# A new order of weight and modulation transfers, and four heads of the second token tile projected earlier

### What is the reference?

```python
def first_block(x, ...):
    t = attention(x, a_w_in, a_w_out, rel_bias)        # 8 heads of 128, bias by relative position
    h = layer_norm(ALPHA * x + t, ln_g[0, 0], ln_b[0, 0])
    f = moe_ffn(h, ...)                                # 32 experts, top 4, 12 MB of weights each
    return layer_norm(ALPHA * h + f, ln_g[0, 1], ln_b[0, 1])

def second_block(x, c, w_mod, b_mod, ...):
    c_act = silu(c)
    for i in range(2):
        mod = einsum('bd,dm->bm', c_act, w_mod[i]) + b_mod[i]
        sh_a, sc_a, gt_a, sh_f, sc_f, gt_f = split(mod, 6)
        h = modulate(rmsnorm(x, g_mix_pre[i]), sh_a, sc_a)
        o = (stick_breaking_attention if i == 0 else forgetting_attention)(h @ w_qkv[i])
        x = x + gt_a * rmsnorm(o @ w_o[i], g_mix_post[i])
        h = modulate(rmsnorm(x, g_ffn_pre[i]), sh_f, sc_f)
        x = x + gt_f * rmsnorm(gated_ffn(h), g_ffn_post[i])
    return x
```

### Which lines change?

In both paired attentions the weights of the second and third pair are issued ahead of the modulation rows that stood between them, and those of the fourth ahead of two sets of rows. In the first attention heads 0 to 3 of the second token tile are projected after six heads of the first tile, ahead of turning the last probabilities, and the end projects only heads 4 to 7; a new semaphore lets the first pair of expert 0 load once they are done. The flip of the bias tiles comes after the first scores, and ScalarE issues the bias transfer ahead of the high part of the tokens.

```diff
--- before.py
+++ after.py
@@ -296,6 +296,7 @@
         bgu_turned = sem("bgu_turned")
         stack_ready = sem("stack_ready")
         y_half = sem("y_half")
+        wo_half_used = sem("wo_half_used")
         xn_half = sem("xn_half")
         lgp_ready = sem("lgp_ready")
         gate_sum_ready = sem("gate_sum_ready")
@@ -433,15 +434,17 @@
                 if p == 1:
                     sp.wait_ge(xt_turned, 12)
                 pair_weights(p, 1, (1,))
-                mod_rows(p, 1)
                 sp.wait_ge(qkv_done, NG * p + 1)
                 sp.wait_ge(xlo_ready, p + 1)
                 pair_weights(p, 1, (2,))
                 part_used(p, 1)
-                mod_rows(p, 2, [lambda c=c: pair_weights(p, 2, (c,)) for c in range(3)])
-                mod_rows(p, 3, [] if p else [lambda n=n: out_weights(p, n) for n in range(2)])
+                pair_weights(p, 2)
+                mod_rows(p, 1)
+                mod_rows(p, 2)
                 part_used(p, 3)
-                mod_rows(p, 4, [lambda c=c: pair_weights(p, 3, (c,)) for c in range(3)])
+                pair_weights(p, 3)
+                mod_rows(p, 3)
+                mod_rows(p, 4, [] if p else [lambda n=n: out_weights(p, n) for n in range(2)])
                 mod_rows(p, 5, [] if p else [lambda n=n: out_weights(p, n) for n in range(2, 4)])
                 if p == 0:
                     part_used(0, 5)
@@ -557,11 +560,12 @@
             expert_pair(0, 3, 6)
             expert_pair(0, 4, 8)
             sp.dma_start(b_dn_rows, a["moe_b_down"][0]).then_inc(b_dn_loaded, 16)
+            sp.wait_ge(wo_half_used, 1)
+            expert_pair(0, 0, 0)
             sp.wait_ge(y_done, 1)
             sp.dma_start(b_gu_rows, a["moe_b_gate_up"][0]).then_inc(b_gu_loaded, 16)
             sp.wait_ge(y_done, 2)
-            for q in range(2):
-                expert_pair(0, q, 2 * q)
+            expert_pair(0, 1, 2)
             ahead_slots(3, 1)
             sp.wait_ge(xn_ready, TT)
             ahead_slots(4, 1)
@@ -851,9 +855,10 @@
                     turn_gate_sums()
                 if p == 0 and first:
                     turn_vectors()
-                    flip_bias()
                 scores(p, g, first)
                 turn_v(p, g, s)
+                if p == 0 and first:
+                    flip_bias()
                 if not first:
                     values(p, g - 1, 1 - s)
             def attention(p):
@@ -869,6 +874,10 @@
                         for s in range(2):
                             step(p, i * 2 + s, i, s, False)
                 project_part(p, 0, 0, NG - 2)
+                if p == 0:
+                    pe.wait_ge(max_ready, NG)
+                    pe.wait_ge(v_evac, NG)
+                    project_part(0, 1, 0, 4).then_inc(wo_half_used, 1)
                 if p == 1:
                     decay_sums(NG - 1)
                 else:
@@ -921,9 +930,9 @@
                 project_part(p, 0, NG - 1, NG).then_inc(y_done, 1)
                 if p == 0:
                     for n in range(2):
-                        for k in range(KD):
+                        for k in range(4, KD):
                             last = mm(bank(2 + n), OT[:, k, P:T], wo_r[:, k, n * HALF:(n + 1) * HALF],
-                                      start=(k == 0), stop=(k == KD - 1))
+                                      start=False, stop=(k == KD - 1))
                         last.then_inc(y_done if n else y_half, 1)
                     return
                 project_part(p, 1, 0, NG).then_inc(y_done, 1)
@@ -1405,10 +1414,10 @@
                     fn(gate_sums[n], banks(2 * n, D), ACT.Copy).then_inc(gate_sum_ready, 1)
 
             columns(0)
-            tokens_high(0)
             act.wait_ge(bias_written, 16)
             act.dma_start(bias_tiles, bass.AP(tensor=bias_d.tensor, offset=0, ap=[[1, P], [384, 8], [1, T]]))\
                .then_inc(bias_loaded, 16)
+            tokens_high(0)
             act.wait_ge(cond_loaded, 16)
             fn(cc[:, :], cc[:, :], ACT.Silu).then_inc(silu_ready, 1)
             attention(0)
```

### Where does the old version spend its time?

One profiled execution on the slowest core, in us unless ns is written; L12 is line 12 of the kernel. 1 busy time (PEld: TensorE's weight loads), 2 busy tenths in 40 slices (PEclk: granted clock), 3 DMA queues, 4 the chain that ended last, 5 costly groups with the idle time before them and its releaser, 6 DMA issues.

```text
span 1829.2 us, 24602 instructions
## 1 busy us (share of the span) xinstructions
PE 1735.0 (95%) x9364; PEld 1044.9 (57%) x9364; DVE 852.0 (47%) x1444; ACT 506.2 (28%) x735; POOL 22.0 (1%) x68
## 2 busy tenths in 40 slices
PE   7799999999999999999999997899999989989997
PEld 5775333333333333333333335785999978759997
DVE  3663332232232231313223135663999758657675
ACT  3431111111111111111111114674443355443342
POOL 1000000000000000000000001000000000000000
PEclk9897999999999999999999998999999989999999
DMA  7798899999999999999999996774788359626662
GB/s 226 263 335 343 346 427 427 428 428 429 429 429 427 429 429 428 427 429 429 428 428 429 428 413 233 234 236 157 251 275 278 103 166 305 219 74 191 193 185 69
DMA packets 199554, 585.51 MB, mean 320 GB/s; under 512 B 10828, under 2 KB 151444, under 8 KB 174516
## 3 DMA queue, kind: packets, MB, share of 16 engines
q1 hardware_dynamic: 196416, 583.58, 82.6%
q10 hardware_dynamic: 3092, 1.30, 0.3%
HBM read 583.78 MB, written 1.08 MB: 320 GB/s over the span
## 4 chain that ended last, share of the span: by engine, by line
issue 98%; POOL 1%; POOLq 0%; DVE 0%; DVEq 0%
POOL stats L641 1%; POOLq L640 0%; DVE x_rows L1778 0%; POOLq L613 0%; DVE ps L1776 0%; DVEq L1777 0%; POOL mask_causal L614 0%; POOL mask_strict L614 0%; POOL identb L614 0%; POOL uinc L614 0%; POOL ustrict L614 0%; POOL ltri L614 0%; POOL flip L614 0%; POOLq L635 0%; POOL scratch L636 0%
## 5 line engine op out<-in xcount | busy, mean ns | idle before, releaser
L1900 DVE TENSOR_TENSOR scratch<-ps,scratch 128x512 f32<-128x512 f32 x32 | 22.1, 692 | 643.1 <-PE ps L1119 643.1
L1107 PE MATMUL ps<-big,scratch 128*64 128x512 f32 x1360 | 300.2, 594 | 13.2 <-DMA big<-in_moe_w_gate_up 12.4
L947 PE MATMUL ps<-x_split,w_split 128*128 128x256 f32 x1344 | 243.6, 283 | 0.0
L1107 PEld LDWEIGHTS ps<-big,scratch 128*64 128x64 f32 x1360 | 95.8, 137 | 212.7 <-issue 182.8
L947 PEld LDWEIGHTS ps<-x_split,w_split 128*128 128x128 f32 x1344 | 212.2, 192 | 3.6 <-DVE w_split L1546 0.5
L950 PE MATMUL ps<-x_split,w_split 128*128 128x256 f32 x672 | 190.2, 283 | 0.0
L720 PE MATMUL ps<-x_split,w_split 128*128 128x256 f32 x528 | 156.3, 296 | 2.2 <-DVE w_split L1551 2.2
L1107 PE MATMUL ps<-weights_and_columns,scratch 128*64 128x512 f32 x688 | 152.3, 594 | 5.0 <-DMA weights_and_columns<-in_moe_w_gate_up 5.0
L1136 PE MATMUL ps<-big,scratch 128*64 128x512 f32 x704 | 156.6, 597 | 0.0
L1435 ACT ACTIVATE scratch<-ps 128x1024 f32<-128x1024 f32 x32 | 32.8, 1024 | 434.9 <-PE ps L1107 434.9
L722 PE MATMUL ps<-x_split,w_split 128*128 128x256 f32 x528 | 150.7, 285 | 0.0
(11 more groups left out here) (340 smaller groups left out, 2119.4 us busy)
## 6 DMA issues: line engine op xcount, KB each, us to landing
big<-in_moe_w_gate_up SPq DMA_DIRECT2D x85, 2048.0 KB, 31.1
big<-in_moe_w_down SPq DMA_DIRECT2D x44, 2048.0 KB, 31.6
weights_and_columns<-in_moe_w_gate_up SPq DMA_DIRECT2D x41, 2048.0 KB, 29.8
weights_and_columns<-in_moe_w_down SPq DMA_DIRECT2D x20, 2048.0 KB, 34.1
scratch<-in_w_mod SPq DMA_DIRECT2D x56, 512.0 KB, 5.1
weights_and_columns<-in_w_ffn_gate SPq DMA_DIRECT2D x44, 512.0 KB, 4.1
weights_and_columns<-in_w_ffn_up SPq DMA_DIRECT2D x44, 512.0 KB, 5.4
weights_and_columns<-in_w_ffn_down SPq DMA_DIRECT2D x44, 512.0 KB, 5.5
```

Source lines behind the costliest of these rows:

```text
L947: mm(bank(4 + 2 * s + c, T), hi[:, c, k, :].bitcast(F32R), xs[:, k, part, :].bitcast(F32R), start=(k == 0 and part == 0), stop=False, skip ...
L1107: last = mm(bank(n, HALF, slice(CAP * c, CAP * (c + 1))), xeT[:, k, :], w[k][:, c * D + n * HALF:c * D + (n + 1) * HALF], start=(k == 0), ...
```

### What were the times without the change?

| | |
|---|---|
| time, median of 3 | 1831.66 us (1827.39 to 1831.91) |
| profiled execution: its time, its span | 1830.91 us, 1829.2 us |
| TensorE matmul busy over the span | 1735.0 us (95%) |
| VectorE, ScalarE busy | 852.0 us (47%), 506.2 us (28%) |
| transfers | 585.51 MB, mean 320 GB/s |
| DMA share from 20 to 40 and from 40 to 60 us | 0.51, 0.40 |
| DMA share from 60 to 80 and from 80 to 100 us | 1.00 and 0.98, at 342 GB/s |
| from 800 to 1000 us (experts) | PE busy 191.33 us, DMA share 1.01, 429 GB/s |
| second token tile's projection (L925) | 32 matmul records, 13.90 us, from 143.13 us |

### Did it help?

The edit saved 1.5% of the run time.

The changed kernel took 1802.58 us (median of 4, 1798.41 to 1805.34) against 1830.07 us before (1827.39 to 1831.91); the ratio is 0.9849, with a 95% interval of 0.9824 to 0.9874.

The account below looks back on a forecast made before the run. Up to the experts a serial chain of TensorE, ScalarE and VectorE, held by late weight transfers. 9.8 + 3.9 + 7.2 + 0.8 plus 3 for the clock is 24.7 us, less 3 is 21.7 us: 1810 us, from 1801 to 1823.

Parts of the forecast that it names:

- 9.79 us wait: First attention: TensorE idle until ScalarE's split gets the late last third of the second weight pair; forecast to go, 9.8 us.
- 7.23 us wait: Second attention: the same wait of TensorE, its transfer leaving at 1141.35 us; forecast to go, 7.2 us.
- 3.88 us wait: First attention, fourth weight pair, now issued ahead of two sets of modulation rows: forecast to go, 3.9 us.
- the expert stream moves as a whole: First expert's matmuls, at 183.38 us, wait for VectorE, not a transfer; so the first attention's saving moves the whole stream.
- What the clock adds to a wait: Slow granted clock beside the waits: 3 us gained in the sum, 2 us of it put beside the 9.8 us wait.
- The flip of the bias: First attention: turning the scores ahead of the flipped bias was to give about 0.8 us.
- Late modulation rows: Rows now stand behind the weights, transfers already full from 60 to 100 us; VectorE may wait: 3 us taken off.
- the rival: Six steps each wait some 4 us for late rows, 24 us back, about 1833 us; chance within 0.05, slower 0.03.
- The four heads projected earlier: 8 matmuls, about 3.5 us, leave the end and come before the probabilities: only trading places, no gain.

### Why was the prediction right in its direction and a little short in its size?

**Main cause.** The gain came from the order of the weight transfers in one issuing queue. Before, the last third of the second weight pair stood behind a set of modulation rows whose buffers come free only when VectorE has summed the set before. With that one transfer moved ahead of these rows in both paired attentions, and nothing else changed, the kernel took 1808.86 instead of 1829.34 us; with the whole new order and nothing else, 1803.22 us; with the whole change, 1802.58 us.

**Where the kernel was bound.** The prediction said that TensorE waited for ScalarE, ScalarE for the transfer, and the transfer for its turn in the queue. That was right. It named the split that waited as that of the third head pair; by the code it is that of the third head, the first of the second pair. What TensorE waited for was not this split but ScalarE's copy of v (L1288), which comes behind two parts of the split in ScalarE's program, and by the code the first part already waits until all three transfers of the pair are in. The next projection needs the split itself, and splitting each third as it lands was not tried:

```profile
51.62 1.06 ACT L1265 ACTIVATE w_split<-weights_and_columns 128x1024 fp32r<-128x1024 f32 x1 [10.23 <-DMA weights_and_columns<-in_a_w_in]
...
53.90 0.37 ACT L1288 ACTIVATE scratch<-ps 128x256 f32<-128x256 f32 x1
```

With the change the transfer left at 24.73 instead of 42.97 us and the 9.79 us wait was gone, as was the 7.23 us wait of the second attention, and with the third and fourth pairs ahead of their rows the 3.88 us wait too.

**That the expert stream moves as a whole.** Right. The first expert's matmuls started 19.94 us earlier, and after the experts, which run at about 428 GB/s in both kernels, 17.86 us were still there. Most of the difference is gone by the second expert's start, where 18.24 us were left: in the first expert TensorE's clock was at half speed from about 183 to 190 us after the change, and only from about 203 to 207 us before. By the 2 us windows that is 6.8 against 3.4 us, and 3.4 us more at half speed cost 1.7 us. The last 0.4 us were not followed.

**What the clock adds to a wait: the step that was mis-sized.** The prediction put 3 us on it for three waits. The steps with these waits, 20.9 us in all, took 12.49, 5.61 and 9.01 us longer than undisturbed ones, 27.1 us in all: 6.2 us beside the waits, twice the forecast. The records show how. Behind the 9.79 us wait the projection's matmuls followed one another every 0.21 us instead of 0.12 us for 4 us. These are windows of the kernel before (TensorE's granted clock is the third number from the end):

```profile
50.00:60.00 10.00, 5.67 (x25) 5.50 (x26) 7.04 (x12) 5.10 (x11) 0.00 (x0) 0.50 0.03 10
100.00:110.00 10.00, 6.12 (x38) 5.79 (x37) 7.34 (x12) 5.01 (x11) 0.00 (x0) 0.83 0.79 315
1150.00:1160.00 10.00, 7.63 (x51) 6.61 (x52) 7.32 (x7) 7.44 (x10) 0.00 (x0) 0.72 0.29 79
```

In windows of 2 us the clock was 0.50 until 60 us behind the first wait, 0.59 and 0.55 from 104 to 108 us behind the second, and 0.50 and 0.58 from 1152 to 1156 us behind the third.

**The flip of the bias: the second term that was mis-sized.** It was forecast at 0.8 us, for the scores done during the wait. With the scores moved ahead of the flip alone the step ended 2.4 us earlier, and in the whole change 2.8 us. The scores took 0.8 us of the wait in front of the flip, as forecast, and the flip then ran at full clock, in 3.70 instead of 5.37 us: 1.7 us that were not in the sum. In the time this edit alone is worth about 2 us (ratio 0.9988, 0.9977 to 0.9998); the medians of the whole change and of the new order alone lie only 0.6 us apart, within the scatter of four runs each.

**Late modulation rows: the term taken off, and the rival.** The prediction took 3 us off, and its rival had 24 us given back in six steps (it put that at 1833 us; its sum of 24.7 us less these 24 gives 1831 us). VectorE did wait longer for the rows, 6.0 us instead of 1.0 us between 20 and 130 us, but TensorE waited only 1.2 us for the splits behind them: two steps took 11.44 and 11.36 us instead of 10.53 us, 1.7 us in all. In both a row was 2.8 and 2.2 us late just ahead of the split that TensorE needed; a third row, 1.1 us late, made no step longer. VectorE had slack in its steps, so most of its waits reached nobody. These are the waits of VectorE in the changed kernel, then in the kernel before:

```profile
DVE big L1644 <- DMA big<-in_w_mod: 6.0, 3, 2.8
```

```profile
DVE big L1635 <- DMA big<-in_w_mod: 1.0, 2, 0.6
```

**The four heads projected earlier.** The prediction gave them nothing, and they brought nothing that four runs of each kernel show: without them the changed kernel took 1802.57 us, with them 1802.58 us. But their size was read wrong: it said about 3.5 us for 8 matmuls, and each of these calls leaves two records. The stretch that took them in grew from 15.07 to 21.94 us, and the one that they left shrank from 19.00 to 12.13 us: 6.87 us on either side, so nothing went into the sum.

**The sum.** By the profiled executions: 2.77 us from the flip, 12.49 + 1.01 + 5.61 from the waits of the first attention (1.01 being a step with a wait of 0.83 us that the prediction left out), 1.74 lost on late rows, gives 20.14 us. 0.20 were lost in the routing, 2.08 in the experts and 0.43 up to the second attention's first step; that attention gave 8.91 us, and 0.74 were lost behind it. That is 25.6 us, where the prediction had 21.7 us; the medians have 27.5 us, and the runs of the changed kernel lie 7 us apart. The terms of the sum were 7.3 us too small in all (3.2 for the clock, 2.0 for the flip, 1.0 for the wait left out, 1.3 for the late rows, less 0.1), and 3.5 us that it did not have were lost elsewhere; that these two errors cancel in part is luck. The predicted 1810 us is 7.4 us above the measured time, which lies 1.6 us inside the lower end of the range from 1801 to 1823 us; one of the four runs lay below it.

### What carries over to other kernels?

Where one queue issues all transfers in program order, look for a transfer that is ready to go but stands behind one that waits for a buffer; moving it ahead cost the others nothing here, as the transfers were half idle and the held rows left when they had left before (40.98 against 41.20 us), and one such move, made in two attentions, gave 20 of 27 us. Price a wait of TensorE by the step that holds it against an undisturbed step, not by the idle time alone: here 20.9 us of waits cost 27.1 us. And letting a third engine wait more is cheap as long as it has slack in each step: 5 us more of waiting by VectorE cost 1.7 us.

### What did the hardware show that was not expected?

The same routing code, between the turn of the first rows and the first expert's matmuls, took 23.90 to 26.72 us in six profiled executions, one each of six kernels, as the granted clock was at 0.50 for some 14 us in the shortest, 17 us in two and 20 us in three. Its fall came 5 to 8 us after the turn of the first rows. TensorE had waited just under 2 us for VectorE shortly before, and its matmuls in this stretch are short. The half-speed stretch begins at about 142 us in the changed kernel, and at 144 to 146 us in the kernel that differs from it only in having the four heads put back behind the last one, though the two reach the turn at 136.7 and 136.5 us. The Trainium skill, in "TensorE: Matmul & The Clock Gate", Part 1, calls the warm-up at a kernel's start run-variable. These two executions, in mid-kernel and of two kernels, fit that but do not prove it. So a difference of 3 us between two marks, in one execution each, is no proof of an edit's effect. Why the clock fell again at about 183 us in the changed kernel, with TensorE busy, and at about 203 us before, was not tried; in the kernel with the scores ahead of the flip alone it stayed at 1.00 through the whole first expert, so the 1.7 us that the changed kernel lost there are not shown to come from the change.
